# Dilated attention, its joining and a convolution's projections in one interleaved block

### What does this kernel compute?

```python
q_a = _apply_rope(qkv[:, :, :, 0], cos, sin)       # 3 groups, 8 heads of 64
k_a = _apply_rope(qkv[:, :, :, 1], cos, sin)
v_a = qkv[:, :, :, 2]
o_a = _dilated_mixture(q_a, k_a, v_a)              # windows/dilations (128,1), (512,4), (2048,16)
y_a = (o_a * jax.nn.silu(dsa_z)) @ w_up_a[layer]

cqkv = jax.nn.silu(_causal_depthwise_conv(gdn_qkv, conv_w[layer]))   # 1536 channels, 4 taps
gq, gk, gv = jnp.split(cqkv, [GDN_K_WIDTH, 2 * GDN_K_WIDTH], axis=-1)
...
beta = jax.nn.sigmoid(gdn_b)
o_b = _gated_delta_rule(gq, gk, gv, g, beta)
```

### Which lines change?

- `roped` writes the queries and keys of groups 1 and 2 (tiles 8 to 23) sorted by token modulo 4; attention reads them without a stride.
- `dilated_attention` becomes a program of yields: its product has one PSUM bank instead of two.
- One block weaves attention, its joining and the gates' projection, one behind the other, with the convolution, whose projections have one PSUM bank (7) instead of four, and one instead of two matmuls between yields.
- The convolution's SiLU is no longer done tile by tile. After its last tile ScalarE loads the SiLU table and does three pieces of 2048 columns.
- The buffers of the convolution's results move (values and the shifted input into `x1`), and the delta rule's chain begins with the values' transposition instead of having it in fifth place.

```diff
@@ roped
-            nc.vector.tensor_tensor(out[:, t], ps, cos[0], ALU.mult).then_inc(sem["emptied"], 1)
+            to, scaled, turned = out[:, t], K.tmp[:, t % 2], (ps, cos[0])
+            if t >= 8:
+                to, scaled, turned = to.rearrange("p (a i) -> p a i", a=TT), strided(scaled), (strided(ps), strided(cos[0]))
+            nc.vector.tensor_tensor(to, turned[0], turned[1], ALU.mult).then_inc(sem["emptied"], 1)
             eng.wait_ge(sem["emptied"], t + 1)
-            nc.vector.tensor_tensor(out[:, t], out[:, t], K.tmp[:, t % 2], ALU.add).then_inc(sem["roped"], 1)
+            nc.vector.tensor_tensor(to, to, scaled, ALU.add).then_inc(sem["roped"], 1)
@@ dilated_attention (the order within an engine's list is kept; yields are added)
-                            q, k = strided(qk[r, 8 + 8 * j + m])[:, t], strided(qk[r, 12 + 8 * j + m])[:, t]
+                        q, k = qk[r, 8 + 8 * j + m, at], qk[r, 12 + 8 * j + m, at]
...
-                if u >= 2:
-                    pe.wait_ge(sem["taken"], u - 1)
+            if u >= 1:
+                eng.wait_ge(sem["taken"], u)
...
+        for u in range(steps):
+            yield u / steps
+            if u < n_units:
+                score(u)
+            yield (u + 0.35) / steps
+            if 2 <= u < n_units + 2:
+                turn(u - 2)
+            yield (u + 0.7) / steps
+            if u >= 3:
+                mix(u - 3)
...
+    def scalar(eng, sem):
+        for u in range(n_units + 2):
+            yield (u + 0.3) / steps
+            if u < n_units:
...
+                    nc.scalar.activation(s_sb[:, u % 3, par, :n], s_sb[:, u % 3, par, :n], ACT.Exp, bias=low[:, which, t, hh],
+                                         accum_out=den[:, which, t, hh]).then_inc(sem["exped"], 1)
+            yield (u + 0.6) / steps
@@ first_block
-            dilated_attention(nc, K, lambda n, shape: sb(n, shape, ph2), qk, v, window, causal, far, stat, gatedA)
+            s_sb, pt_sb, peak = sb("s_sb", [P, 3, 2, 2 * P], ph2), sb("pt_sb", [P, 2, 4, P], ph2), sb("d_top", [P, 2, 2], ph2)
+            weave(nc, "da", in_turn(
+                (80, dilated_attention(nc, K, qk, v, window, causal, far, stat, gatedA, s_sb, pt_sb, peak, range(4), (4, 5), 6)),
+                (22, dilated_join(nc, K, z, order, far, stat, far_stat, gatedA, range(4))),
+                (8, gdn_inputs(nc, K, a, h, ba, beta, w_ba, 4)), over=112),
+                conv(nc, K, h, x_c, [qkn[:, t] for t in range(8)] + [vn[:, t] for t in range(4)],
+                     [flat(qkn[:, 0:4]), flat(qkn[:, 4:8]), flat(vn)], (7,)), table=LOG_EXP)
@@ gated_delta
-        weave(nc, "gp", conv(nc, K, h, x_c, qkv, range(4)), in_turn((27, join), (12, gdn_inputs(nc, K, a, h, ba, beta, w_ba, 4)), over=45))
...
+        (4, turns(nc, K, [vn[:, m, c * P:(c + 1) * P] for c in range(TT) for m in range(4)],
+                  lambda c, ps: nc.vector.tensor_tensor(heads(v_beta[:, c]), heads(ps), over_heads(beta[:, c]), ALU.mult), near)),
@@ conv
-            if t >= 4:
-                eng.wait_ge(sem["emptied"], t - 3)
+            if t >= nb:
+                eng.wait_ge(sem["emptied"], t - nb + 1)
             for k in range(KD):
-                if k and k % 2 == 0:
+                if k:
                     yield (t + k / KD) / nt
...
     def scalar(eng, sem):
-        def silu(t):
-            eng.wait_ge(sem["convd"], t + 1)
-            nc.scalar.activation(qkv[:, t], qkv[:, t], ACT.Silu).then_inc(sem["silud"], 1)
-
         for t in range(nt):
-            yield (t + 1.1) / nt
+            yield min(1.0, (t + 1.02) / nt)
             eng.wait_ge(ws.used, first + t + 1)
             if t >= 2:
                 eng.wait_ge(sem["convd"], t - 1)
-            nc.scalar.activation(x_c[:, t % 2, 3:], K.psum[:, banks[t % 4]], ACT.Copy).then_inc(sem["emptied"], 1)
-            if t >= 1:
-                silu(t - 1)
-        silu(nt - 1)
+            nc.scalar.activation(x_c[:, t % 2, 3:], K.psum[:, banks[t % nb]], ACT.Copy).then_inc(sem["emptied"], 1)
+        yield 1.1
+        eng.preload_act_table_set(SILU)
+        for i, x in enumerate(wholes):
+            eng.wait_ge(sem["convd"], 4 * i + 4)
+            nc.scalar.activation(x, x, ACT.Silu)
```

More of the change, by code:

```diff
@@ L765, in attention, with dilated_attention @@
                    tensor=tensor, vector=vector, scalar=scalar)
-def dilated_attention(nc, K, sb, qk, v, window, causal, far, stat, gated):
-    s_sb, pt_sb = sb("s_sb", [P, 3, 2, 2 * P]), sb("pt_sb", [P, 2, 4, P])
-    top = sb("d_top", [P, 2, 2])
+def dilated_attention(nc, K, qk, v, window, causal, far, stat, gated, s_sb, pt_sb, top, sbanks, tbanks, mbank):
     units = [(m, which, t) for m in range(4) for which in range(2) for t in range(TT)]
-    n_units = len(units)
+    n_units, steps = len(units), len(units) + 3
     low, den = stat[:, 0], stat[:, 1]
@@ L779, in keys, with scores, tensor, copied @@
         return 1 if which == 0 and t == 0 else 2
-    with Stage(nc, "dsa", "scored", "masked", "lowered", "exped", "turned", "copied_act", "copied_dve", "mixed", "taken") as st:
-        sem = st.sem
-        def copied(eng, u):
+    def scores(u, par):
+        return K.psum[:, sbanks[2 * (u % 2) + par]]
+    def tensor(eng, sem):
+        def copied(u):
             eng.wait_ge(sem[("copied_act", "copied_dve")[u % 2]], u // 2 + 1)
[L788 to L791, removed]
-                if u >= 2:
-                    pe.wait_ge(sem["masked"], u - 1)
-                for j in range(keys(u)):
[L795 to L799, removed]
-                            q, k = strided(qk[r, 8 + 8 * j + m])[:, t], strided(qk[r, 12 + 8 * j + m])[:, t]
[L801 to L807, removed]
-                for par in range(2):
[L809 to L817, removed]
-                    pe.wait_ge(sem["taken"], u - 1)
[L819 to L837, removed]
@@ new lines, in score @@
+        def score(u):
+            m, which, t = units[u]
+            if u >= 2:
+                eng.wait_ge(sem["masked"], u - 1)
+            at = slice(t * P, (t + 1) * P)
+            for j in range(keys(u)):
+                for par in range(2):
+                    r = slice(par * HD, (par + 1) * HD)
+                    if which == 0:
+                        q, k = qk[r, m, at], qk[r, 4 + m, max(t - 1, 0) * P + j * P:max(t - 1, 0) * P + (j + 1) * P]
+                    else:
+                        q, k = qk[r, 8 + 8 * j + m, at], qk[r, 12 + 8 * j + m, at]
+                    ins = nc.tensor.matmul(scores(u, par)[:, j * P:(j + 1) * P], q, k, start=True, stop=True)
+            ins.then_inc(sem["scored"], 1)
@@ new lines, in turn, with mix @@
+        def turn(u):
+            eng.wait_ge(sem["exped"], 2 * u + 2)
+            if u >= 2:
+                copied(u - 2)
+            for par in range(2):
+                for j in range(keys(u)):
+                    at = (2 * par + j) * P
+                    ins = nc.tensor.transpose(K.psum[:, tbanks[u % 2], at:at + P], s_sb[:, u % 3, par, j * P:(j + 1) * P], K.ident[:])
+            ins.then_inc(sem["turned"], 1)
+        def mix(u):
+            m, which, t = units[u]
+            copied(u)
+            if u >= 1:
+                eng.wait_ge(sem["taken"], u)
+            for j in range(keys(u)):
+                for par in range(2):
+                    hh = slice((2 * m + par) * HD, (2 * m + par + 1) * HD)
+                    vals = v[:, 0, max(t - 1, 0) + j, hh] if which == 0 else v[:, 1 + j, t, hh]
+                    ins = nc.tensor.matmul(K.psum[par * HD:(par + 1) * HD, mbank, :P], vals, pt_sb[:, u % 2, 2 * par + j],
+                                           start=(j == 0), stop=(j == keys(u) - 1))
+            ins.then_inc(sem["mixed"], 1)
@@ new lines, in tensor, with vector, mask @@
+        for u in range(steps):
[8 more added lines that the diff above has]
+                mix(u - 3)
+    def vector(eng, sem):
+        def mask(u):
+            m, which, t = units[u]
+            n = keys(u) * P
+            bias = (window[:, 2 * P - n:], causal[:, :n])[which]
+            eng.wait_ge(sem["scored"], u + 1)
+            if u >= 3:
+                eng.wait_ge(sem["turned"], u - 2)
+            if u >= 2:
+                eng.wait_ge(sem["lowered"], u - 1)
+            for par in range(2):
+                ins = nc.vector.tensor_tensor_reduce(s_sb[:, u % 3, par, :n], scores(u, par)[:, :n], bias, HD ** -0.5,
+                                                     -3e38, ALU.add, ALU.max, top[:, u % 2, par:par + 1])
+            ins.then_inc(sem["masked"], 1)
+            eng.wait_ge(sem["masked"], u + 1)
+            nc.vector.tensor_scalar(low[:, which, t, 2 * m:2 * m + 2], top[:, u % 2], -1.0, None, ALU.mult).then_inc(sem["lowered"], 1)
+        for u in range(steps):
+            yield (u + 0.2) / steps
+            if u < n_units:
+                mask(u)
+            yield (u + 0.6) / steps
+            if 2 <= u < n_units + 2 and u % 2:
```

(111 more changed lines are left out.)

### Where does the old version spend its time?

How to read it: one execution, slowest core, us unless ns; L and a number is a source line. 1 busy time by engine, 2 the same in 40 slices (tenths; PEclk the granted TensorE clock), 3 DMA queues, 4 the chain that set the end, 5 groups by cost and what they waited for, 6 DMA issues and landing times. The chain is left out here.

```text
span 2420.4 us, 35520 instructions
## 1 busy us (share of the span) xinstructions
PE 2190.7 (91%) x15188; PEld 1325.0 (55%) x15188; DVE 901.8 (37%) x1861; ACT 511.3 (21%) x1037; POOL 120.5 (5%) x152
## 2 busy tenths in 40 slices
PE   7999999988998999898999887797797899999995
PEld 3445665545776334484785454595595554444442
DVE  3551064425333012148415665645645322111012
ACT  1000162131122001243023254422421110000001
POOL 0000000003320000000000000120120000000001
PEclk9999999999999999999999998997998899999997
DMA  3222201100001951011131000000002899999996
GB/s 134 72 76 78 78 10 36 62 31 27 25 28 40 383 224 62 27 53 44 35 128 44 1 1 20 8 3 20 9 3 87 365 422 425 424 425 424 424 424 247
DMA packets 52716, 328.42 MB, mean 136 GB/s; under 512 B 5968, under 2 KB 10704, under 8 KB 34256
## 3 DMA queue, kind: packets, MB, share of 16 engines
q1 hardware_dynamic: 51408, 321.94, 33.9%
q0 software_dynamic: 1152, 4.19, 0.5%
HBM read 311.43 MB, written 14.68 MB: 135 GB/s over the span
## 5 line engine op out<-in xcount | busy, mean ns | idle before, releaser
L3253 PE MATMUL psum<-m_ring,m_xg 128*64 128x512 f32 x1024 | 229.3, 603 | 15.5 <-issue 14.4
L258 PE MATMUL psum<-h,wring 128*128 128x512 f32 (+1 forms) x448 | 172.6, 535 | 16.8 <-PEq L93 12.4
L525 PE MATMUL psum<-h,wring 128*128 128x512 f32 x384 | 167.7, 600 | 7.2 <-PEq L93 7.2
L3253 PEld LDWEIGHTS psum<-m_ring,m_xg 128*64 128x64 f32 x1024 | 77.7, 139 | 163.9 <-issue 162.6
L258 PEld LDWEIGHTS psum<-h,wring 128*128 128x128 f32 x448 | 84.5, 195 | 83.8 <-issue 73.4
L525 PEld LDWEIGHTS psum<-h,wring 128*128 128x128 f32 x384 | 73.9, 193 | 101.0 <-issue 101.0
L3238 PEld LDWEIGHTS psum<-m_sel,m_htok 128*128 128x128 f32 x1024 | 119.5, 196 | 13.7 <-issue 12.2
L3238 PE MATMUL psum<-m_sel,m_htok 128*128 128x128 f32 x1024 | 123.8, 280 | 1.4 <-DVE m_sel L3229 1.4
L3278 PE MATMUL psum<-m_ring,m_hid_t 128*64 128x512 f32 x512 | 113.4, 595 | 0.7 <-ACT m_hid_t L3381 0.7
L3263 DVE TENSOR_TENSOR m_hid<-rstd,psum 64x512 f32<-64x512 f32 x32 | 22.1, 691 | 229.0 <-ACT rstd L3259 229.0
L2342 PE MATMUL psum<-h,wring 128*128 128x256 f32 (+1 forms) x288 | 98.2, 493 | 1.3 <-PEq L93 1.2
(11 more groups left out here) (573 smaller groups left out, 3566.4 us busy)
## 6 DMA issues: line engine op xcount, KB each, us to landing
m_ring<-in_w_gate SPq DMA_DIRECT2D x32, 2048.0 KB, 25.4
m_ring<-in_w_up SPq DMA_DIRECT2D x32, 2048.0 KB, 27.3
m_ring<-in_w_down SPq DMA_DIRECT2D x64, 1024.0 KB, 25.6
wring<-in_w1f SPq DMA_DIRECT2D x60, 512.0 KB, 3.5
ada_ring<-in_w_ada SPq DMA_DIRECT2D x12, 2048.0 KB, 10.4
wring<-in_w2f SPq DMA_DIRECT2D x31, 512.0 KB, 3.5
expert_rows<-tmp SPq DMA_DIRECT2D x16, 512.0 KB, 26.6
wring<-in_w1v SPq DMA_DIRECT2D x12, 512.0 KB, 3.5
```

Source lines behind the costliest of these rows:

```text
L258: m = nc.tensor.matmul(place(t, out), lhs, rhs, start=(k == 0), stop=(k == KD - 1))
L525: m = nc.tensor.matmul(K.psum[:, banks[t % 4]], ws.weights(first + t, k), h[:, k], start=(k == 0), stop=(k == KD - 1))
L3253: m = nc.tensor.matmul(K.psum[i * SLOTS:(i + 1) * SLOTS, UP + s], W.xg[:, k, s], w[:, k], start=(k == 0), stop=(k == KD - 1))
```

### How long did it take before?

| what | us |
|---|---|
| time, median of 3 (lowest to highest) | 2412.08 (2409.9 to 2414.49) |
| span of the profiled execution | 2420.4 |
| TensorE busy in the span | 2190.7 (91%) |
| VectorE busy | 901.8 (37%) |
| ScalarE busy | 511.3 (21%) |
| first score matmul of dilated attention starts | 305.68 |
| first projection matmul of the convolution starts | 374.44 |
| first matmul of the delta rule's block starts | 492.52 |

### Faster or slower?

New time over old: 1.0069, so slower.

The changed kernel takes 2430.85 us, median of 5 (2427.13 to 2436.25); the kernel before takes 2412.08 us in the same comparison. The ratio is 1.0069, with a 95% interval of 1.0047 to 1.0090: slower by 18.8 us. The forecast was 2415 us with a range up to 2426 us.

The account below looks back on a forecast made before the run. TensorE was taken to bound the attention stretch, with only some 4 us idle to fill. About 13 us removed and 18 us added gave 5 us, less some doubt about the waits: 2415 us predicted, range 2402 to 2426 us.

Parts of the forecast that it names:

- Attention's strided reads: Dilated attention's scores: eight instructions take 1.30 us strided, 0.71 us without; sixteen far units at 0.59 us less give 9.4 us.
- VectorE's stride in the rotary turn: Rotary turn: the stride moves from TensorE's score reads to VectorE, taken to be off the path.
- Waits for the one bank: Interleaved convolution: TensorE waits for ScalarE's copy behind two exponentials; four or five tiles at 2 to 3 us, four about 1.
- The three SiLU pieces: Block's end: pieces behind the last copy, estimated 2 us each; the 4.49 us gap grows by about 3 us.
- handover from attention to joining: Interleaved block, where attention passes to joining: costs 1 us more.
- 13 us removed, 18 us added, 5 us in all: Whole kernel: about 13 us removed, 18 us of waits, longer end and handover added; hence 5 us, less some doubt about waits.
- The way to the faster side: Merged order: TensorE's other work covers the copies, only the end grows; 13 us nearly whole, about 2402 us; faster: chance 0.31.

### Why the forecast had the right direction and too small a size

The main cause of the 18.8 us is that TensorE stands still in the interleaved block, above all for the ScalarE copy that empties the convolution's only PSUM bank, and then often runs at half clock for a while. In the traces the block, from the end of the stage ahead of attention to the delta rule's first matmul, is 18.2 us longer: TensorE stood idle 13.4 us more (13.6 us of waits for that copy are new) and worked 4.9 us more, although its scores had become 9 us cheaper. Moving that copy ahead of the exponentials in ScalarE's list, nothing else, took the kernel from 1.0069 to 1.0010 times the time before, some 14 us. Requesting the gates' weights at the block's start as well brought it to 0.9986 (0.9967 to 1.0005).

- **Attention's strided reads cost TensorE 9.4 us.** Right for TensorE's work: eight score instructions of a far unit fell from 1.30 to 0.72 us. As time it is less. The sorted storage alone made the kernel faster by 0.17% (0.03 to 0.32%), about 4 us, in part because TensorE then waited 4.2 instead of 1.9 us for ScalarE's copies of the transposed weights.
- **VectorE's stride in the rotary turn is off the path.** Right: its two operations per tile that now read with a stride rose from 0.69 to 1.07 and 1.09 us, while the projections of that stage were busy for 167.0 us against 167.7 and waited no longer.
- **Waits for the one bank: four or five of 2 to 3 us, four of about 1 us, 14 us in all.** Right in the sum: eight waits, of 2.78, 2.30, 2.19, 1.72, 1.77, 1.27, 0.78 and 0.78 us, together 13.6 us. The mechanism is also the one given, the copy behind the exponentials of a unit just scored; with the copy moved ahead the waits were 2.7 us.
- **The three SiLU pieces lengthen the block's end by 3 us.** Right by the traces: the gap is 7.75 us instead of 4.49. Its share in the time was not tried by a run of its own. The 1 us more for the handover from attention to joining did not show: TensorE has no idle time there.
- **13 us removed, 18 us added, 5 us in all.** Here it failed, in the term for TensorE's own work. The waits came out as summed: idle time in the block rose from 11.1 to 24.4 us. But the work should have fallen from 176.7 us to 176.7 - 9.4 = 167.3 us, and it was 181.6 us. The sum took every instruction at the pace it had before, and had no term for a lower clock or for a longer list. With both waits taken away and the same instructions in the same order the work took 169.7 us, so 11.9 us of the 14.3 are half clock in the wake of waits. An estimate from busy time and granted clock agrees: 15.3 us lost to half clock in the changed kernel, 3.4 us with the waits gone. The kernel before had lost 6.8 us itself, which the 176.7 us hold. Against it the 14.3 us divide into 8.5 us more half clock and 5.8 us by which the interleaved list is longer at full clock (166.3 us against 169.9 - 9.4). No run tried the second part, and its cause stays open. It depends on the order of the pieces: at full clock a unit with four projection instructions took 3.59 us from 317.73 us on, no more than both took apart (1.82 us with the sorted storage alone, and 1.77 us for four of a long run), but 3.78 us from 354.53 us on, in another order.
- **The way to the faster side, that transpositions and products cover the copies.** It did not come about, and covered copies would not have been enough for it: with both waits nearly gone the block is still no shorter than with the sorted storage alone (181.3 and 181.2 us). TensorE had only some 4 us of idle time in attention to give to other work, so the interleaving had little to win there. Against that it lengthened the end by 3.3 us and, by the estimate, the list itself by some 5 us.

What the half clock cost varied. Taking the bank's waits away saved 5.3 us of working time and having the gates' weights in time 5.7 us, but 3.4 us of the first fell at the block's end, where that edit changed nothing, and the second is some 10 us saved at the end less 4.6 us more lost in attention, where waits were the same. That the two add up to nearly 11.9 us is partly chance.

A rival cause was that packed narrow matmuls bring the clock down. It holds only in part. With their weights there in time the gates' packed matmuls of 128x16 ran at full pace, 1.85 us for sixteen instead of up to 3.43 us, so packing alone does not do it. But in the traces, one of each kernel, it goes with how long the clock stays low after a wait. The kernel before waited 2.06 us for the same weights, had 12 to 36 projection instructions behind each group of narrow matmuls, and lost an estimated 3.4 us to half clock there; the changed kernel waited 2.16 us, had two to six, and lost 10.2 us. With more projections between them again the loss there was 3.2 us behind a wait of 4.15 us; that kernel was still no faster (1.0084), as the waits for the bank stayed at 14.2 us and cost more half clock in attention. The joining's 64 matmuls of 32x8 came with half clock in every kernel, the one before included, and so are no part of the loss.

The Trainium skill's page "TensorE: Matmul & The Clock Gate" describes, in its section "A second HAM failure mode: psum-queue depth-cycling", how frequent short idle times between groups of matmuls make the clock alternate between its two levels. The trace agrees: after a wait of 2.78 us for the bank the next four transpositions took 1.06 instead of 0.60 us.

### What carries over to other kernels?

When two programs share engines that run in order, look at what stands ahead of each instruction that frees a buffer: a copy of 0.6 us behind two exponentials cost TensorE up to 2.8 us, and moving it took one line. Interleaving can pay where the bounding engine has idle time; here it had some 4 us in attention, and the new hand-overs cost more than that. And price a wait of TensorE above its length: here 12.8 us of waits brought 11.9 us of slower work with them. Where a wait can't be avoided, look at what follows it: here the clock was back sooner where long matmuls followed than where packed narrow ones did.

### What did the runs show of the hardware?

- Single waits of 2 to 3 us within dense work often brought the clock to half for several microseconds, but not each time: in the three kernels with such waits for the bank, seven of ten were followed by slow work. After the wait of 2.78 us in the changed kernel the four transpositions took 1.06 us; after waits of 2.30 and 2.19 us the next projections went on at 1.10 us for two, as usual. With the same three waits and only the gates' weights requested earlier, all three were followed by slow work.
- Waits of 2.06 to 4.15 us ahead of the gates' first matmuls of 128x16 were followed by half clock in all five traces that have one. In the changed kernel most of the 24 us that followed ran slowly, four projection instructions in 3.76 instead of 1.96 us. Without the wait the same matmuls kept the full clock (1.00 from 480 to 494 us).
- 64 matmuls of 32x8 in a row, 7.1 to 8.9 us, came with half clock in all seven traces, in the changed kernel without an idle time in the 6 us ahead of them: the clock was 0.73 from 437.57 to 450 us.
- Reading with a stride of four float32 elements took a VectorE operation over 128x512 from 0.69 to 1.07 and 1.09 us, and eight score instructions on TensorE from 0.72 to 1.30 us.
- Loading a table on ScalarE took 1.28 us each time it occurred in the block. The Trainium skill's page "ScalarE: Activation LUTs" gives about 1283 ns in its section "What ACT_TABLE_LOAD costs"; the trace agrees.
